# An even layer's recurrence decays grown by doubling products of gates, and its side jobs spread over single k-tiles

## The chip, the cores and the metric

The kernel runs on one core of a Trainium2 chip. The metric is the device time of one launch in microseconds (us), the median of the runs shown. TensorE is PE in the profile (PEld its weight loads), VectorE is DVE, ScalarE is ACT, GpSimd is POOL and SyncE is SP. L498 is line 498 of the kernel before.

## What is computed

One inference step of a trunk with two layers over 128 context tokens and 256 latent tokens, model width 1024. Every layer normalises and modulates its input with shifts, scales and gates that come from a conditioning vector (12,288 modulation columns in all, from `w_ada`). Layer 0, the even one, is what matters here: one input projection feeds a recurrence (4 heads, state 128 x 128, run forwards and backwards) and a windowed attention (8 query heads), and both go through one output projection. Then each layer has a squared-ReLU MLP. Layer 1 has a differential attention. The recurrence, cut to its core:

```python
g_f = log(lb[0] + (1 - lb[0]) * sigmoid(zf))        # log of the forget gate f; the same backwards with zb
k   = 1 - exp(g_f)
cum = cumsum(g_f)                                   # in chunks, along the tokens
decay[t, s] = exp(cum[t] - cum[s])   for s <= t     # the product of the gates after s, up to t
att[t, s]   = sum over k of q[t, k] * k[s, k] * decay[t, s, k]
o = att @ v + (q * exp(cum)) @ state
state = exp(cum[-1]) * state + (k * exp(cum[-1] - cum)).T @ v
```

## The kernel before, in words

All 384 tokens stay in SBUF, features on the 128 partitions (`xT`, 8 k-tiles of 128 x 384). A matrix is streamed in units of 1024 x 256, 1 MB each: SP loads a unit into one of four `raw` buffers, ACT splits off a high part (`wH`, L921), DVE the rest (`wL`, L1337; POOL does both for four units), and TensorE multiplies three passes, high by high, high by low and low by high, into one of two PSUM buffers `G` (L498, L503). The operand has the same two parts, `opH` and `opL`. The even layer has 13 units for its input projection: 0 to 3 the forget gates, 4 and 5 the queries of the recurrence, 6 to 8 query, key and value of the attention, 9 and 10 the recurrence's values, 11 and 12 its output gate. Units 13 to 16 are the output projection. Each unit is 8 k-tiles.

The modulation columns come in 48 tables `ada` of 1 MB each, by the same four buffers: `ada_mm` (L519) multiplies a table with the conditioning vectors into PSUM buffer OB, ACT copies the result (`ada_copy`, L930), TensorE turns it (`ada_turn`, L473) into PSUM buffer TB, and DVE adds it up (`ada`, L1348). A buffer of `raw` is given back when a unit's split or a table's copy is done; SP loads strictly in the order of the list `STREAM`. Tables 0 to 7 are done before unit 0, 8 to 20 one in each unit, 21 to 35 in the tail behind unit 12, 36 to 47 in layer 1.

The recurrence is worked in 7 levels of halves (blocks of 2, 4, ... 128 tokens) and two groups of 6 tiles, as 16 steps `hg0` to `hg15`. At a level, queries of one half meet keys of the other, each decayed to the border between them. Before, DVE sums the logs of the gates along the tokens (`scans`, L1434). For each step POOL subtracts the sum at the border (`hg_args`, L1761 to L1764), ACT exponentiates (`hg_exps`, L1018), DVE multiplies by queries and keys (`hg_muls`, L1470 and L1474), TensorE multiplies six pairs into PSUM buffer SC (`hg`, L576), and DVE picks the level's entries out of SC into `att` (`hg_pick`, L1481), which frees SC. The attention's 12 blocks `swa` use the same SC for scores: TensorE (L604), DVE's maximum (L1504), ACT's exponentials (L1033), DVE's division (L1497), TensorE's turns into TB (L473), ACT's copies (L1026), TensorE's values into OB (L624), ACT's copy (L1028). `tile` does the pairs of tiles and the final states, `hgO` and `hgN` a head's output and its norm.

Every engine runs its instructions in the order in which its block is written, so the lists `EVEN_SIDE` and `EVEN_TAIL` (a place per half unit, and the tail) set the order on all four engines. On ACT and DVE, what empties unit u out of `G` and splits unit u + 2 is written behind the jobs of unit u's halves, and ahead of those of unit u + 1.

Of the kernel before, what the change touches and what calls it, by code (L numbers as in the profile page):

```python
# [20 lines left out]
F32 = mybir.dt.float32  # L21
# [8 lines left out]
P = 128  # L30
# [4 lines left out]
UC = 256  # L35
# [31 lines left out]
def high_count(u):  # L67
# [7 lines left out]
EVEN_SIDE = {(6, 1): ["hg0"], (7, 0): ["hg1"], (7, 1): ["hg2"], (8, 0): ["hg3"], (8, 1): ["hg4"],  # L75
             (9, 0): ["hg5", "tq"]}
for _n in range(7):
    EVEN_SIDE[((19 + _n) // 2, (19 + _n) % 2)] = ["tk"] * (_n == 0) + [f"hg{6 + _n}", f"swa{_n}"]
EVEN_TAIL = ["swa7", "hg13", "swa8", "hg14", "swa9", "hg15", "swa10", "swa11", "swa12", "swa13", "pre", "tile"]
TAIL_ADA = 21  # L80
EVEN_JOBS = [j for n in range(2 * 13) for j in EVEN_SIDE.get((n // 2, n % 2), [])] + EVEN_TAIL
# [15 lines left out]
def psum_uses():  # L97
# [7 lines left out]
    def swa(s):  # L105
        if s >= 2:
            tb.extend([f"swaP{s - 2}.0", f"swaP{s - 2}.1"])
            ob.append(f"swaO{s - 2}")
        if s < N_SWA:
            sc.append(f"swa{s}")  # L110

    def even_jobs(jobs):
        for name in jobs:
            kind, i = job(name)
            if kind == "hg":
                sc.append(name)
            elif kind == "tq":
                tb.extend([f"tq{j}" for j in range(4)])
            elif kind == "tk":
                tb.append("tk")  # L120
            elif kind == "tile":
                sc.append("att8")
                tb.extend(["kf_turned", "kb_turned"])
                ob.extend(["state_f", "state_b"])
            elif kind == "swa":
                swa(i)

    for u in range(13):
        ob.append(f"ada{8 + u}")
        even_jobs(EVEN_SIDE.get((u, 0), []))  # L130
        even_jobs(EVEN_SIDE.get((u, 1), []))
        tb.append(f"ada{8 + u}")
    def tail_ada(a):
        if a > TAIL_ADA:
            tb.append(f"ada{a - 1}")
        if a < 36:
            ob.append(f"ada{a}")

    for n, name in enumerate(EVEN_TAIL):
        even_jobs([name])  # L140
        tail_ada(TAIL_ADA + n)
    for h in range(H_A):
        ob.append(f"hgO{h}")
        if h:
            tb.append(f"hgN{h - 1}")
        tail_ada(33 + h)
    tb.append("hgN3")
# [56 lines left out]
def side_jobs(u, half):  # L204

    jobs = EVEN_SIDE.get((u, half), [])
    return [j for j in jobs if j.startswith("hg")], [j for j in jobs if not j.startswith("hg")]


def step_backbone_kernel(nc, t):  # L210
    ctx = ExitStack()
    with ctx:
# [28 lines left out]
        def arena(parts):  # L241
# [8 lines left out]
        (X, hq, kk, E, vtok, att, qout, kout, vout, qT, kT, PB, PT, obuf, S0, swaK, swaV, ropeE, masks,  # L250
         wmask, idbf) = arena([
            ("X", [P, 2, 12, 129], F32),
            ("hq", [P, 12, P], F32),
            ("kk", [P, 2, 12, P], F32),
            ("E", [P, 2, 2048], F32),
# [58 lines left out]
        tot = small[:, 78:86].rearrange("p (d h) -> p d h", d=2)  # L314
# [5 lines left out]
        adat = small[:, 96:100].rearrange("p (i c) -> p i c", c=2)  # L320

# [8 lines left out]
        def swa_sq(u):  # L330
# [24 lines left out]
        sig_set, f_set, logf_set, k_set, scans_done, silu_sig = (  # L355
            sem(n) for n in ("sig_set", "f_set", "logf_set", "k_set", "scans_done", "silu_sig"))
        hg_arg, hg_exp, hg_mul = sem("hg_arg"), sem("hg_exp"), sem("hg_mul")
        tile_arg, tile_exp, tile_mul, s0_set = (sem(n) for n in ("tile_arg", "tile_exp", "tile_mul", "s0_set"))
# [7 lines left out]
        ro_rstd, ro_set = sem("ro_rstd"), sem("ro_set")  # L366
# [98 lines left out]
        def _(pe):  # L465
# [9 lines left out]
            def gemm_half(u, half, *args, **kw):  # L475
                gemm_tiles(u, 4 * half, 4 * half + 4, *args, **kw)

            def gemm_tiles(u, n0, n1, form, moving, ready=None, order=range(KT), g=0, middle={}):
# [10 lines left out]
                for n in range(n0, n1):  # L489
# [18 lines left out]
                    if n % 4 in middle:  # L508
                        middle[n % 4]()
# [82 lines left out]
            def swa(s):  # L592

                if s >= 2:
                    swa_turn(s - 2, 0)
                if s < N_SWA:
                    ti, pair = s // 4, s % 4
                    lo, hi = keys_of(ti)
                    take("sc", f"swa{s}")
                    pe.wait_ge(tb_free, TB_USE["tk"] + 1)  # L600
                    for hh in range(2):
# [1339 lines left out]
```

## Time and profile before

| | us |
|---|---|
| median of 3 runs (lowest, highest) | 1221.4 (1219.9, 1223.15) |
| span of the profiled execution | 1220.1 |
| its own device time | not listed apart from the span |
| even layer: unit 0 begins | 46.84 |
| unit 6 begins | 115.94 |
| tail behind unit 12 | about 252.5 to 307.2 |
| second half of unit 13 | 350.64 to 357.3 |
| first MLP begins | 396.27 |

A row of the timeline has the start, the duration, the engine, the line, the operation, what it writes and reads, and in brackets the idle time ahead of it with what ended that. Durations of TensorE overlap, so its pace is read from one start to the next. Windows give busy time per engine in a stretch, and the granted clock as a share of full speed.

### The profile page before, as it was taken

To read this page: it belongs to the slowest core of one execution; us is meant where nothing else is said; L and a number is where in the kernel's file an instruction comes from. 1 tells how busy PE (TensorE), PEld (TensorE's weight loads), DVE (VectorE), ACT (ScalarE), POOL (GpSimd) and SP (SyncE) were. 2 spreads that over 40 slices of the span, in tenths; PEclk is the share of its full clock that TensorE was granted. 3 is DMA by queue.
4 is the path that set the end of the run, shared out by engine and by line. 5 is a ranking of instruction groups with operands and counts; after the bars stand their busy time and mean duration, and the time that the engine had idled before them with its cause. 6 is when DMAs were issued, how large, how long until landed. Compare 5 with 4: busy or idle time off the path is not lost.

```text
span 1220.1 us, 17080 instructions
## 1 busy us (share of the span) xinstructions
PE 1092.3 (90%) x6938; PEld 988.5 (81%) x6938; DVE 590.0 (48%) x872; ACT 473.9 (39%) x738; POOL 228.2 (19%) x205
## 2 busy tenths in 40 slices
PE   6599878889776999999999698999786999999998
PEld 2389867655666999999999587787576999999997
DVE  1655757754335544444343725556546443434432
ACT  3355434444432423324242435545632433333241
POOL 0403575401113100001010333113003101000010
PEclk9699989999989999999999899999887999999999
DMA  9756442437542343434434264353212244334321
GB/s 322 251 176 207 139 138 74 138 109 231 162 140 75 101 131 110 138 104 136 138 104 138 73 208 133 119 172 105 91 41 97 75 133 135 117 127 138 104 69 52
DMA packets 157089, 160.23 MB, mean 131 GB/s; under 512 B 3626, under 2 KB 155716, under 8 KB 157028
## 3 DMA queue, kind: packets, MB, share of 16 engines
q1 hardware_dynamic: 155028, 156.50, 39.6%
q0 software_dynamic: 528, 1.70, 0.4%
q10 hardware_dynamic: 1472, 1.18, 0.3%
q8 instruction: 43, 0.70, 0.2%
q14 instruction: 18, 0.15, 0.0%
HBM read 156.09 MB, written 3.28 MB: 131 GB/s over the span
## 4 chain that ended last, share of the span: by engine, by line
PE 76%; DVE 11%; ACT 7%; issue 4%; POOL 2%; DMA 0%; SPq 0%; DVEq 0%; ACTq 0%
PE G L498 54%; PE G L503 7%; PE TB L473 3%; PE OB L519 2%; PE SC L537 2%; ACT wH L921 1%; DVE nbuf L1372 1%; PE OB L822 1%; PE SC L576 1%; DVE E L1474 1%; DVE wL L1337 1%; DVE opL L1380 1%; DVE E L1470 1%; PE OB L624 1%; PE TB L519 1%
## 5 line engine op out<-in xcount | busy, mean ns | idle before, releaser
L498 PE MATMUL G<-opH,wH 128*128 128x384 f32 x768 | 269.1, 350 | 31.2 <-DVE opL L1380 25.7
L498 PE MATMUL G<-opL,wH 128*128 128x384 f32 x768 | 262.5, 342 | 0.0
L498 PE MATMUL G<-opH,wL 128*128 128x384 f32 x768 | 262.2, 341 | 0.0
L921 ACT ACTIVATE wH<-raw 128x2048 fp32r<-128x2048 f32 x93 | 177.6, 1910 | 208.7 <-PE G L498 208.7
L1337 DVE TENSOR_TENSOR wL<-raw,wH 128x2048 fp32r<-128x2048 f32 x93 | 214.8, 2310 | 55.4 <-ACT wH L921 53.7
L498 PEld LDWEIGHTS G<-opH,wH 128*128 128x128 f32 x768 | 148.7, 194 | 40.4 <-issue 25.0
L498 PE MATMUL G<-hidH,wH 128*128 128x384 f32 x512 | 175.6, 343 | 0.0
L498 PE MATMUL G<-hidL,wH 128*128 128x384 f32 x512 | 173.6, 339 | 0.0
L498 PE MATMUL G<-hidH,wL 128*128 128x384 f32 x512 | 173.6, 339 | 0.0
L498 PEld LDWEIGHTS G<-opL,wH 128*128 128x128 f32 x768 | 148.8, 194 | 1.2
L498 PEld LDWEIGHTS G<-opH,wL 128*128 128x128 f32 x768 | 148.5, 193 | 0.0
L1391 DVE SCALAR_TENSOR_TENSOR xT<-G,mods,xT 128x128 f32<-128x128 f32 (+1 forms) x160 | 55.7, 410 | 165.4 <-PE G L498 165.4
L503 PE MATMUL G<-wH,opH 128*128 128x256 f32 x408 | 123.1, 302 | 7.7 <-DVE opL L1380 7.7
L1848 POOL TENSOR_TENSOR relu<-relu 128x768 f32<-128x768 f32 x32 | 47.0, 1468 | 435.7 <-ACT relu L1183 435.7
L503 PE MATMUL G<-wH,opL 128*128 128x256 f32 x408 | 116.7, 286 | 0.0
L503 PE MATMUL G<-wL,opH 128*128 128x256 f32 x408 | 116.6, 286 | 0.0
L1605 DVE TENSOR_TENSOR hidL<-relu,hidH 128x768 fp32r<-128x768 f32 x32 | 30.7, 958 | 165.7 <-POOL relu L1848 165.7
L498 PEld LDWEIGHTS G<-hidL,wH 128*128 128x128 f32 x512 | 96.2, 188 | 0.7
L498 PEld LDWEIGHTS G<-hidH,wH 128*128 128x128 f32 x512 | 96.2, 188 | 0.7
L498 PEld LDWEIGHTS G<-hidH,wL 128*128 128x128 f32 x512 | 96.2, 188 | 0.0
L503 PEld LDWEIGHTS G<-wH,opH 128*128 128x128 f32 x408 | 79.5, 195 | 15.3 <-issue 14.5
L1183 ACT ACTIVATE relu<-G 128x768 f32<-128x768 f32 x32 | 26.0, 812 | 159.2 <-PE G L498 159.2
(232 smaller groups left out, 1406.2 us busy)
## 6 DMA issues: line engine op xcount, KB each, us to landing
raw<-in_w_mlp SPq DMA_DIRECT2D x64, 1024.0 KB, 5.2
raw<-in_w_ada SPq DMA_DIRECT2D x48, 1024.0 KB, 6.3
raw<-in_w_in_even SPq DMA_DIRECT2D x13, 1024.0 KB, 5.4
raw<-in_w_in_odd SPq DMA_DIRECT2D x12, 1024.0 KB, 5.0
raw<-in_w_out_even SPq DMA_DIRECT2D x4, 1024.0 KB, 5.2
raw<-in_w_out_odd SPq DMA_DIRECT2D x4, 1024.0 KB, 5.0
xin<-in_x_sample SPq DMA_DIRECT2D x1, 1024.0 KB, 6.2
out_y_sample<-yout SPq DMA_DIRECT2D x1, 768.0 KB, 4.0
```

What stands on the lines that cost most here:

```text
L473: return pe.transpose(out, src, ident[0:n, 0:n])
L498: mm = pe.matmul(G[:, s, 512 * m:512 * m + NTOK], w[:, s, k, P * m:P * m + P], a[:, k, :], start=first and q == 0, stop=last and q == 2)
L503: mm = pe.matmul(G[:, s, UC * tt:UC * tt + UC], a[:, k, P * tt:P * tt + P], w[:, s, k, :], start=first and q == 0 and tt != 1, stop=last a ...
L519: mm = pe.matmul(out[32 * j:32 * j + 32, 0:UC], cst[:, k, :], raw[:, pos % RAW, k, :], start=k < 4, stop=k >= 4, skip_group_check=True, ti ...
L537: mm = pe.matmul(SC[:, 0:NTOK], ones[:, :], nbuf[:, k % 2, :], start=k == 0, stop=k == KT - 1)
L576: mm = pe.matmul(SC[:, P * m:P * m + P], E[:, grp, 1024 + P * m:1024 + P * m + P], q, start=True, stop=True, skip_group_check=True)
L921: act.activation(wH[:, u % 2, :, :], raw[:, pos % RAW, :, :], ACT.Copy).then_inc(w_high, 1)
L1183: act.activation(r.rearrange("p (m n) -> p m n", m=2), G[:, u % 2, :].rearrange("p (m n) -> p m n", m=2)[:, :, 0:NTOK], ACT.Relu).then_inc ...
L1337: dve.tensor_tensor(wL[:, u % 2, :, :], raw[:, pos % RAW, :, :], wH[:, u % 2, :, :].bitcast(F32), ALU.subtract).then_inc(w_split, 1)
L1391: ins = dve.scalar_tensor_tensor(xT[:, k, a:b], G[:, u % 2, 512 * m + a:512 * m + b], mods[:, layer, KT * gate + k, c:c + 1], xT[:, k, a:b ...
L1605: dve.tensor_tensor(hidL[:, 2 * i:2 * i + 2, :].rearrange("p a b -> p (a b)"), relu2[:, u % 2, :], hidH[:, 2 * i:2 * i + 2, :].rearrange(" ...
L1848: pool.tensor_tensor(relu2[:, u % 2, :], relu[:, u % 2, :], relu[:, u % 2, :], ALU.mult).then_inc(relu2_set, 1)
```

## The change

The gates f stay as they are, and no logs, sums or exponentials are taken of them. POOL multiplies neighbours: products over 2, 4, ... 128 tokens (`spans`, seven products per direction, in `F`, `T37` and parts of `vtok` and `obuf` that are still unused). Queries `Qx` and keys `Kx` are kept per direction and grow in place: from level to level DVE multiplies one half of each by the span of the other half (`hg_grow`, four products of 384 elements per step). TensorE reads a step's queries straight out of the two `Qx` in alternating runs (`joined`), and ACT copies the two halves of the keys together into `hq` (`hg_mix`, two copies per step). The first two steps are the diagonal, from `hq` and the sum of the two keys. At the end `Qx`, `Kx` and the last span are what `tile` and `states` used to exponentiate.

`EVEN_SIDE` and `EVEN_TAIL` are replaced by `EVEN_SLOTS`: a job's place is behind one k-tile (8u + n), on TensorE, and in the same order on ACT and DVE, where a unit's jobs still stand ahead of what empties that unit. Tables 8 to 35 are spread two to a unit (0 to 4) and three to a unit (5 to 10), the product behind k-tiles 0, 3, 5 and the turn one k-tile later; `STREAM` follows. The steps stand at slots 50, 53, 55, 57 ... 81, the attention at 76 to 104, `tile` at 84, states at 90, heads at 91 to 101. Behind unit 12 only the values of the last attention block are left. The gate of unit 12 and the split of unit 14 come behind the attention's operand parts on ACT and DVE.

```diff
+def adas_of(u):
+    if u < 5:
+        return [8 + 2 * u, 9 + 2 * u]
+    return [18 + 3 * (u - 5) + j for j in range(3)] if u < 11 else []
...
-for _u in range(2, 15):
-    STREAM += [("a", 6 + _u), ("u", _u)]
-STREAM += [("a", a) for a in range(21, 36)]
-STREAM += [("u", _u) for _u in range(15, U_ODD + 2)]
+for _u in range(11):
+    STREAM += [("a", _a) for _a in adas_of(_u)] + [("u", _u + 2)]
+STREAM += [("u", _u) for _u in range(13, U_ODD + 2)]
...
+def even_slots():
+    at = {}
+    def put(slot, name):
+        at.setdefault((slot // 8, slot % 8), []).append(name)
+    for i in range(N_HG):
+        put([50, 53][i] if i < 2 else 55 + 2 * (i - 2), f"hg{i}")
+    put(74, "tq")
+    put(76, "tk")
+    for s in range(N_SWA + 3):
+        if s >= 2:
+            put(76 + 2 * s, f"swaA{s}")
+        if s < N_SWA + 2:
+            put(77 + 2 * s, f"swaB{s}")
+    put(84, "tile")
+    put(90, "state")
+    for h in range(H_A):
+        put((91, 93, 97, 99)[h], f"hgO{h}")
+        put((93, 95, 99, 101)[h], f"hgN{h}")
+    for u in range(13):
+        for j, a in enumerate(adas_of(u)):
+            put(8 * u + (0, 3, 5)[j], f"ada{a}")
+            put(8 * u + (1, 4, 6)[j], f"adt{a}")
+    return at
...
             def hg(i):
-                grp, lev = i % 2, i // 2
+                grp, lev = i % 2, i // 2 - 1
                 take("sc", f"hg{i}")
-                pe.wait_ge(hg_mul, i + 1)
+                if lev < 0:
+                    pe.wait_ge(hg_set, i + 1)
+                else:
+                    pe.wait_ge(mix_set, i - 1)
                 for m in range(6):
-                    q = hq[:, 6 * grp + m, :] if lev == LEVELS else E[:, grp, P * m:P * m + P]
-                    mm = pe.matmul(SC[:, P * m:P * m + P], E[:, grp, 1024 + P * m:1024 + P * m + P], q,
-                                   start=True, stop=True, skip_group_check=True)
+                    n = 6 * grp + m
+                    k, q = (att[:, n, :], hq[:, n, :]) if lev < 0 else (hq[:, n, :], joined(Qx, n, 2 ** lev))
+                    mm = pe.matmul(SC[:, P * m:P * m + P], k, q, start=True, stop=True, skip_group_check=True)
...
             for u in range(13):
                 form = "tok" if u in Q_SWA + KV_SWA + V_A else "fm"
-                for half in range(2):
-                    steps, others = side_jobs(u, half)
-                    gemm_half(u, half, form, (opH, opL), op_ready(0) if u == 0 else None,
-                              middle={2: lambda: even_jobs(steps)})
-                    if half == 0:
-                        ada_mm(8 + u)
-                    even_jobs(others)
-                ada_turn(8 + u)
+                gemm_tiles(u, 0, KT, form, (opH, opL), op_ready(0) if u == 0 else None,
+                           middle={n: lambda n=n: even_jobs(EVEN_SLOTS.get((u, n), [])) for n in range(8)})
+            even_jobs(EVEN_TAIL)
...
+            def hg_mix(i):
+                if not 2 <= i < N_HG:
+                    return
+                grp, hf = i % 2, 2 ** (i // 2 - 1)
+                full("sc", f"hg{i - 2}")
+                act.wait_ge(hg_set, i - 1)
+                for h in range(2):
+                    dst, src = (x.rearrange("p a (c h j) -> p (a c) h j", h=2, j=hf)[:, :, h, :]
+                                for x in (hq[:, 6 * grp:6 * grp + 6, :], Kx[:, h, 6 * grp:6 * grp + 6, :]))
+                    ins = act.activation(dst, src, ACT.Copy)
+                ins.then_inc(mix_set, 1)
...
             for u in range(13):
...
+                even_jobs(EVEN_JOBS[u])
                 if u in Z_F + Z_B:
                     gates(u)
...
-                even_jobs(others1)
-                split(u + 2)
+                if u < 12:
+                    split(u + 2)
...
+            even_jobs(EVEN_TAIL)
+            act.wait_ge(gemm_done, GATE[1] + 1)
+            act.wait_ge(ob_free, OB_USE[f"swaO{N_SWA - 1}"] + 1)
+            for k in range(4):
+                act.activation(opH[:, 4 + k, :], obuf[:, k, :], ACT.Copy).then_inc(oph_set, 1)
+            gate_sig(GATE[1])
+            split(14)
...
+            def hg_grow(i):
+                grp, lev = i % 2, i // 2 - 1
+                if lev < 0:
+                    return
+                if i == 4:
+                    dve.wait_ge(span_set, 2)
+                if i >= 4:
+                    dve.wait_ge(hg_set, i - 1)
+                hf = 2 ** lev
+                for d in range(2):
+                    span = spans_of[lev][:, d, 6 * grp:6 * grp + 6, :].rearrange("p a (c h) -> p (a c) h", h=2)
+                    for x, half in ((Qx[:, 1 - d], 1 - d), (Kx[:, d], d)):
+                        v = x[:, 6 * grp:6 * grp + 6, :].rearrange("p a (c h j) -> p (a c) h j", h=2, j=hf)[:, :, half, :]
+                        ins = dve.tensor_tensor(v, v, span[:, :, 1 - half:2 - half].broadcast_to([P, 6 * P // (2 * hf), hf]),
+                                                ALU.mult)
+                ins.then_inc(hg_set, 1)
...
+            def spans(d):
+                for lev in range(LEVELS):
+                    x = spans_of[lev][:, d, :, :].rearrange("p m (c h) -> p m c h", h=2)
+                    ins = pool.tensor_tensor(spans_of[lev + 1][:, d, :, :], x[:, :, :, 0], x[:, :, :, 1], ALU.mult)
+                    if lev < LEVELS - 1:
+                        settle(ins)
+                ins.then_inc(span_set, 1)
```

## Rows read from the trace of the kernel before

**Rows 1.** The page: busy us, share of the span, instructions.

```profile
PE 1092.3 (90%) x6938; PEld 988.5 (81%) x6938; DVE 590.0 (48%) x872; ACT 473.9 (39%) x738; POOL 228.2 (19%) x205
```

**Rows 2.** Windows: stretch, length, busy us per engine, PEclk, DMA share, GB/s.

```profile
46.84:67.07 20.23, 14.32 (x66) 12.10 (x67) 16.73 (x26) 5.07 (x13) 9.77 (x2) 0.63 0.53 169
...
67.07:76.85 9.78, 9.78 (x70) 8.91 (x68) 5.97 (x11) 5.53 (x6) 0.83 (x1) 1.00 0.24 70
...
67.07:115.94 48.87, 48.87 (x333) 44.54 (x332) 27.35 (x48) 26.90 (x29) 11.71 (x12) 1.00 0.59 187
115.94:206.22 90.28, 73.79 (x595) 66.59 (x594) 61.86 (x72) 39.49 (x56) 53.15 (x57) 0.94 0.43 137
206.22:252.50 46.28, 39.96 (x238) 30.63 (x237) 32.93 (x63) 22.73 (x46) 17.15 (x13) 0.96 0.28 92
252.50:307.20 54.70, 47.93 (x393) 28.98 (x391) 26.73 (x77) 23.50 (x67) 3.75 (x2) 0.97 0.60 194
307.20:350.64 43.44, 32.60 (x247) 26.48 (x243) 13.98 (x29) 18.63 (x37) 3.29 (x2) 0.94 0.48 157
...
350.64:357.31 6.67, 6.67 (x24) 6.35 (x24) 1.35 (x3) 0.03 (x1) 3.54 (x7) 0.64 0.46 176
```

**Rows 3.** Waits, 57 to 350.6: total us, times, longest.

```profile
PE SC L576 <- DVE E L1474: 10.1, 5, 3.3
...
PE SC L604 <- DVE att L1481: 5.5, 3, 2.0
```

**Rows 4.** Timeline of TensorE, units 0, 1, 10 and 12.

```profile
53.35 0.52 PE L498 MATMUL G<-opH,wL 128*128 128x384 f32 x1
...
71.44 1.07 PE L519 MATMUL OB<-raw,cst 128*32 128x256 f32 x16
72.44 0.44 PE L498 MATMUL G<-opH,wH 128*128 128x384 f32 x1
...
76.71 0.38 PE L473 MATMUL TB<-ident,adarow 128*128 128x128 f32 x2
...
201.22 1.60 PE L576 MATMUL SC<-E 128*128 128x128 f32 x12 [1.30 <-ACT nbuf L1033]
202.58 0.36 PE L503 MATMUL G<-wH,opH 128*128 128x256 f32 x1
...
247.69 0.91 PE L604 MATMUL SC<-kT,qT 64*128 64x384 f32 x2
...
252.54 0.44 PE L473 MATMUL TB<-ident,adarow 128*128 128x128 f32 x2
```

**Rows 5.** Timeline of ACT, end of unit 0 and begin of unit 1.

```profile
62.38 0.80 ACT L958 ACTIVATE opH<-nbuf,mods 128x128 fp32r<-128x128 f32 x2 [0.64 <-DVE nbuf L1372]
...
67.13 0.81 ACT L993 ACTIVATE kk<-G 128x768 f32<-128x768 f32 x1 [3.68 <-PE G L498]
...
69.70 1.90 ACT L921 ACTIVATE wH<-raw 128x2048 fp32r<-128x2048 f32 x1
```

**Rows 6.** Timeline of DVE, units 1, 6 and 7.

```profile
71.63 2.29 DVE L1337 TENSOR_TENSOR wL<-raw,wH 128x2048 fp32r<-128x2048 f32 x1
...
122.71 0.95 DVE L1470 TENSOR_TENSOR E<-E,hq 128x768 f32<-128x768 f32 x1
123.57 1.02 DVE L1474 TENSOR_TENSOR E<-E,kk 128x384 f32<-128x384 f32 x2
...
135.16 1.04 DVE L1481 COPY_PREDICATED att<-masks,SC 128x768 f32<-128x768 uint8 x1
136.09 2.05 DVE L1470 TENSOR_TENSOR E<-E,hq 128x768 f32<-128x768 f32 x1
138.06 2.40 DVE L1474 TENSOR_TENSOR E<-E,kk 128x384 f32<-128x384 f32 x2
```

**Rows 7.** Timeline of POOL, rotary products of unit 6.

```profile
136.02 1.30 POOL L1773 TENSOR_TENSOR PT<-PB,ropeE 128x512 f32<-128x512 f32 x1
137.27 1.99 POOL L1774 TENSOR_TENSOR qout<-PB,ropeE 128x512 f32<-128x512 f32 x1
```

**Rows 8.** The page, DMA issues: count, KB each, median us to landing.

```profile
raw<-in_w_ada SPq DMA_DIRECT2D x48, 1024.0 KB, 6.3
```

More of the change, by code:

```diff
@@ L74 @@
 N_SWA = 12
[L75 to L81, printed above, removed]
+def even_slots():
[21 more added lines that the diff above has]
+    return at
+EVEN_SLOTS = even_slots()
+EVEN_TAIL = EVEN_SLOTS.pop((13, 0))
+EVEN_JOBS = [[name for n in range(8) for name in EVEN_SLOTS.get((u, n), [])] for u in range(13)]
 N_DIFF = 3 * H_C
@@ L103, in psum_uses @@
         ob.append(f"ada{k}")
[L105 to L110, printed above, removed]
     def even_jobs(jobs):
@@ new lines, in swa_scores @@
+            def swa_scores(s):
+                ti, pair = s // 4, s % 4
+                lo, hi = keys_of(ti)
+                take("sc", f"swa{s}")
+                pe.wait_ge(tb_free, TB_USE["tk"] + 1)
+                for hh in range(2):
+                    h = 2 * pair + hh
+                    b0 = 64 * (h // 4)
+                    mm = pe.matmul(SC[:, 512 * hh:512 * hh + hi - lo], qT[b0:b0 + 64, h % 4, P * ti:P * ti + P],
+                                   kT[b0:b0 + 64, lo:hi], start=True, stop=ti == 0, skip_group_check=True)
+                    if ti:
+                        off = 512 * hh + (P if ti == 1 else 0)
+                        mm = pe.matmul(SC[:, off:off + P], idbf[:, :], wmask[:, ti - 1, :], start=False,
+                                       stop=True, skip_group_check=True)
+                mm.then_inc(sc_full, 1)
@@ new lines, in swa_values @@
+            def swa_values(b):
+                ti, pair = b // 4, b % 4
+                take("ob", f"swaO{b}")
+                kv = HD * (2 * pair // 4)
+                vals = [vout[:, 0, kv:kv + HD]] if ti == 0 else \
+                    [vout[:, 1, kv:kv + HD], vout[:, 2, kv:kv + HD], swaV[:, kv:kv + HD]]
+                for hh in range(2):
+                    pe.wait_ge(tb_free, TB_USE[f"swaP{b}.{hh}"] + 1)
+                    for n, v in enumerate(vals):
+                        mm = pe.matmul(OB[64 * hh:64 * hh + 64, 0:P], v, PT[:, NTOK * hh + P * n:NTOK * hh + P * n + P],
+                                       start=n == 0, stop=n == len(vals) - 1, skip_group_check=True)
+                mm.then_inc(ob_full, 1)
@@ new lines, in swa_out, with swa_exps @@
+            def swa_out(b):
+                full("ob", f"swaO{b}")
+                act.activation(obuf[:, b % 4, P * (b // 4):P * (b // 4) + P], OB[:, 0:P], ACT.Copy).then_inc(ob_free, 1)
+            def swa_exps(s):
+                nk = P if s // 4 == 0 else NTOK
+                act.wait_ge(negm_set, s + 1)
+                for hh in range(2):
+                    ins = act.activation(swa_probs(s)[:, hh, 0:nk], SC[:, 512 * hh:512 * hh + nk], ACT.Exp,
+                                         bias=negm[:, hh:hh + 1], scale=HD ** -0.5,
+                                         accum_out=ssum[:, s % 2, hh:hh + 1])
+                ins.then_inc(sc_free, 1)
+                act.activation(esink[:, s % 2, :], dsink, ACT.Exp).then_inc(exp_set, 1)
@@ new lines, in swa_share @@
+            def swa_share(b):
+                nk = P if b // 4 == 0 else NTOK
+                dve.wait_ge(exp_set, b + 1)
+                if b >= 2:
+                    dve.wait_ge(tb_full, TB_USE[f"swaP{b - 2}.1"] + 1)
+                settle(dve.tensor_tensor(den, ssum[:, b % 2, :], esink[:, b % 2, :], ALU.add))
+                settle(dve.reciprocal(rden[:, b % 2, :], den))
+                for hh in range(2):
+                    p = swa_probs(b)[:, hh, 0:nk]
+                    ins = dve.tensor_scalar(p, p, rden[:, b % 2, hh:hh + 1], None, ALU.mult)
+                ins.then_inc(p_set, 1)
```

599 lines of the change are left out of this document (226 added, 373 removed).

## The prediction, made before the result

> **What bounds the kernel now.** I read the page first, for the engines' shares [rows 1]: TensorE is busy 90% of the span, DVE, the next of the computing engines, under half. The change touches only the even layer, so the stretches of that layer come next [rows 2]. There TensorE runs without a gap from 67.07 to 115.94, then is idle for 16.5 us of 90.3, 6.3 of 46.3, 6.8 of 54.7 and 10.8 of 43.4. The waits say on what: the decay products on DVE, and the copy of picked scores that frees the one score buffer SC [rows 3]. So the layer is bound by TensorE's own sequence plus some 45 us of waits behind ACT and DVE, and the sum has to ask of each moved job what stands ahead of it in those two queues. The sum runs from unit 0's start at 46.84 to the end of out unit 13's second half at 357.3 [rows 2]; what follows there (residual, norm, MLP) is unchanged. The profiled span is 1220.1; the page gives no separate time for that execution. The runs' median is 1221.4, so 1.3 lies around the span, and I add the difference to the median.
>
> **Prices at full clock** [rows 4]. Four k-tiles take 4.27 us (72.44 to 76.71), so 1.07 each; a product with a modulation table ("table") takes 1.00, its turn 0.14; one hg step (six score products) 1.36. A latent attention block, 247.69 to 252.54 with 0.9 of waiting in it, costs 4.4 with its first turn; a context block 1.95 (estimate: its score, turns and values are 128 wide, not 384). One latent block per two k-tiles is 6.5 us of TensorE.
>
> **Unit 0, +7.0 us.** Now one table is multiplied after k-tile 3. In the change the first stands behind k-tile 0 and its turn behind k-tile 1. The turn needs ACT's copy of it, and on ACT that copy is queued behind all of `shift(0)`, whose last instruction ends at 63.18 [rows 5]. TensorE, which has two k-tiles done by 53.9 [rows 4], so waits until 63.5, where it now has more than four. Left are six k-tiles, a table and two turns, 63.5 + 0.55 + 6.4 + 1.14, and a start at the low clock: the half unit after the idle stretch at 350.64 took 6.67 at a granted 0.64 instead of 4.27 [rows 2, 4], so 2.4. Unit 1 starts at 74.0, not 67.07.
>
> **Units 1 to 5, +15.7 us.** The same queue: ACT first empties the unit just finished and splits a weight block, 67.13 to 71.5 [rows 5], 4.45 us into the next unit, and only then copies the table of k-tile 0 (0.4). TensorE reaches that table's turn after 1.07 + 1.0 + 1.07 = 3.14 and waits 1.73. Today it is turned a half unit after its product and nothing waits. A unit with two tables is 8 x 1.07 + 2 x 1.14 + 1.73 = 12.55 against 9.78 today (67.07 to 76.85) [rows 2, 4]; four of them +11.1. Unit 5 has three tables and a DVE queue longer by the three first products (0.95 each [rows 6]), 14.4: +4.6. What goes: 24 scans and the logs, which lie beside TensorE here and cost nothing now. The added span products on POOL (14, about 9 us in all, an estimate from its 1.30 for 512 elements [rows 7]) run where POOL is idle: nothing, and if they were late only the fifth hg step would see it, 30 us later. SP's queue: two or three tables stand ahead of each weight unit in the ring of four. A table's load waits for a split that ends on DVE 6.8 us into the unit before (73.9 less 67.07 [rows 6]), and is needed 6.8 us after that; the median load of a table took 6.3 to land [rows 8]. I take 0; an issue that queues behind another could cost up to 1 us in each of four units.
>
> **Units 6 to 10, +37.7 us.** TensorE's work: 40 k-tiles, 15 tables, 16 hg steps, the q and k turns, six attention scores with their turns and values, the tile products: 101 us. One hg step costs DVE a pick of 0.94 and four products of 384 elements at 0.5 [rows 6], 3.0; with a split of 2.2, a norm and a scale of 0.95 each per unit, DVE has 16 to 17 us of work in a unit where TensorE has 17.7: nearly level, so each hand-over shows. Removed: the exponentials on ACT and the subtractions on POOL, which lie ahead of the products now; added: a mixing copy on ACT (two of 384, 0.9). Waits: unit 6, 1.6 (table turn). Units 7 and 8, 3.2 each: SC is freed late, because DVE first does norm, split and scale, and a table's copy stands on ACT behind a mix that waits for DVE's products, slowed by the rotary work on POOL. Beside POOL's rotary products two of DVE's took 2.40 instead of 1.02, and one of 768 elements 2.05 instead of 0.95 [rows 6, 7]; I take 1.2 per product, so a step's four take 4.8. Bounds are 2.0 and 6. Unit 9, 10.1: the q turns need buffer TB, held by a table that DVE takes up only after a pick and four such products (5.8); the rest is two scores behind picks (1.05 each) and a table copy behind an attention exponential (1.5). Unit 10, 9.0: first scores of the block behind split, pick and growth. Sum 101 + 27 = 128 against 90.3.
>
> By the Trainium skill, page SBUF — State Buffer, section Who interferes with whom, a VectorE instruction with two SBUF inputs and a GpSimd one that reads SBUF exclude each other, the loser blocking for the winner's whole instruction; the trace agrees in direction (2.40 against 1.02). With each product behind one rotary instruction of up to 2.0 us [rows 7], a step would take some 9 instead of 4.8 (an estimate by that page), and the sum would be about 6 us more.
>
> **Units 11 and 12, +27.5.** Work 61: 16 k-tiles, the rest of the attention, states, heads. Waits 12.9: at each unit's start ACT does the last exponential, empties the unit and splits (up to 8 us in unit 12, where the gate's three instructions come on top), while TensorE has 4.7 of work until a turn needs ACT's copy: 2.5 and 4.0; the rest are heads' reads and values sharing OB. The chain from a score over maximum and exponential to the freed SC is shorter than a block's 6.5 and stays covered. Sum 73.8 against 46.3.
>
> **The tail, -54.7 and -32.5.** The stretch 252.50 to 307.20 goes whole. 307.20 to 357.3 becomes twelve k-tiles (12.8), a wait of 1.4 for the last attention part and 3.3 for unit 14's weights, whose split now stands behind the last gate on ACT: 17.6 instead of 50.1.
>
> **Sum.** 7.0 + 15.7 + 37.7 + 27.5 - 54.7 - 32.5 = +0.7. Two terms are not in it. A consumer starts about 0.25 after TensorE issues its next instruction (the hg products at 201.22 to 202.82, the next matmul at 202.58 [rows 4]); some 14 hand-overs on the path, +3. And the granted clock: it is 0.94 to 0.97 in the stretches with such waits [rows 2], and 90 us that now lie without a gap or in the tail become such stretches; between 0 and 8, I take 3. **+6.7: 1228.** Removed work thus buys little, because what it hid was not on the path: the same TensorE work stays, and about 45 us of waits give way to about 60.
>
> **Rivals.** (a) *The waits in units 7 to 12 dissolve* (45 us with the tail's 4.7 in my sum). DVE nearly balances TensorE, so a few tenths less per step let it run ahead. For it: products alone take 0.5, ACT and POOL are relieved, and today's run of hg steps waits chiefly on contended ones [rows 3]. Against: tables and turns queued behind unit-end work stay. With two thirds gone, -30: 1198; with half, 1206. It decides once a step costs DVE under 3 us also beside POOL. (b) *The terms cancel*: 1217.8 to 1225, no more is needed than 4 us off the added terms. (c) *More low clock and strided reads*. TensorE pauses every second k-tile; if 50 us from unit 6 on are granted as unit 0 is, 0.63 and not 0.95 [rows 2], a third of them is lost, 16 us: 1244. The step's joined operands are read in runs of 1, 2, 4 ...; no row shows that: nothing, or at most a second 1.36 in the first two of 14. On the clock the Trainium skill (TensorE: Matmul & The Clock Gate, HAM oscillation) says that pauses in feeding TensorE throttle it again; the stretch from 350.64 [rows 2] agrees for one pause. (d) *It doesn't do what it says*: the tail could keep its waits if the heads fall behind; that is part of the forecast's upper side.
>
> **Numbers.** 0.3%, 3.7 us, is about what a measurement of this kernel can tell. Forecast (slower by 4 to 18 us) 0.42, (c) beyond that 0.10, (b) 0.20, (a) 0.28. Predicted 1228. The range 1206 to 1243 takes in half of (a) and most of (c), leaving out under 0.2. The forecast's own range is 1225 to 1240. Faster 0.28, same 0.20, slower 0.52.
>
> **What would show it.** Right: unit 0's pause from about 53.9 to 63.5, ended by ACT's table copy; 1.7 us at the first table turn of units 1 to 5; unit 6 starting near 139; a pause before the q turns ended by DVE; the 15 tables gone from behind unit 12; first out half near 342. Wrong: no pause in unit 0, or unit 12 ending before 325, which would be (a); a clock under 0.9 in units 6 to 12, (c).

## The result, and the profile after

The changed kernel takes 1231.31 us (median of four runs, 1230.16 to 1243.12), the kernel before 1221.07 on the same chip: the ratio is 1.0105, 95% interval 1.0061 to 1.0148. Slower, as forecast (1228, range 1206 to 1243). The profiled execution of the changed kernel took 1232.43 us with a span of 1230.6. Its line numbers are those of the changed kernel: k-tiles are L534 and L539, turns L509, a table's product L555, its copy on ACT L960.

The page's first line, to be held against [rows 1]:

```profile
PE 1091.5 (89%) x6938; PEld 986.5 (80%) x6938; DVE 566.3 (46%) x862; ACT 458.1 (37%) x742; POOL 174.5 (14%) x160
```

DVE, ACT and POOL lost 24, 16 and 54 us of work, TensorE none, and the span grew by 10.5. The same window before and after, from unit 0's start to the end of unit 13, columns as in [rows 2]:

```profile
46.84:357.31 310.47, 264.15 (x1880) 215.67 (x1880) 180.94 (x313) 136.36 (x246) 102.37 (x94) 0.93 0.48 154
...
44.47:368.10 323.63, 265.48 (x1880) 214.61 (x1880) 157.79 (x303) 120.53 (x250) 50.85 (x54) 0.91 0.47 150
```

TensorE's idle time in it went from 46.3 to 58.2 us and its granted clock from 0.93 to 0.91. So the time went into TensorE's waits and, for a smaller part, its clock. The windows by stage (units 0, 1 to 5, 6 to 8, 9, 10, 11, 12 with what follows it, out units 13 and 14 up to the end of unit 13):

```profile
44.47:71.45 26.98, 15.60 (x84) 12.46 (x85) 17.99 (x30) 5.46 (x14) 11.70 (x6) 0.62 0.62 199
71.45:137.89 66.44, 58.82 (x439) 47.54 (x439) 25.16 (x39) 25.64 (x31) 14.83 (x18) 1.00 0.70 225
137.89:199.46 61.57, 57.31 (x512) 49.86 (x511) 45.83 (x71) 23.89 (x44) 14.48 (x14) 0.97 0.72 230
199.46:235.33 35.87, 26.07 (x202) 21.66 (x200) 18.98 (x36) 11.28 (x28) 4.24 (x7) 0.86 0.43 138
235.33:272.51 37.18, 28.07 (x204) 20.40 (x203) 16.16 (x51) 12.12 (x39) 2.05 (x2) 0.91 0.35 114
272.51:310.34 37.83, 32.72 (x195) 23.93 (x194) 12.69 (x35) 16.34 (x42) 0.00 (x0) 0.95 0.13 42
310.34:350.43 40.09, 32.28 (x187) 24.80 (x185) 13.67 (x33) 19.35 (x46) 0.00 (x0) 0.87 0.09 27
350.43:368.10 17.67, 14.61 (x72) 13.97 (x72) 7.32 (x11) 6.44 (x10) 3.55 (x7) 0.90 0.37 128
```

Unit 0 takes 26.98 us instead of 20.23, units 1 to 5 66.44 instead of 48.87, units 6 to 10 134.6 instead of 90.3; the two long stretches behind unit 12 are gone, and the whole comes out 10.8 us later (368.10 against 357.3). From unit 9 up to unit 13 the granted clock is 0.86 to 0.95, where [rows 2] had 0.94 to 0.97. Where TensorE waits first, and its longest wait in unit 12, on its timeline:

```profile
61.71 0.69 PE L509 MATMUL TB<-ident,adarow 128*128 128x128 f32 x2 [10.61 <-ACT adarow L960]
...
76.44 0.44 PE L509 MATMUL TB<-ident,adarow 128*128 128x128 f32 x2 [1.53 <-ACT adarow L960]
...
209.86 0.87 PE L509 MATMUL TB<-ident,qout 128*128 128x128 f32 x3 [4.20 <-DVE small L1370]
...
318.89 0.90 PE L509 MATMUL TB<-ident,PB 128*128 128x128 f32 x3 [3.82 <-ACT PT L1040]
```

ACT's timeline at the end of unit 0 shows what stands ahead of the second of these turns, in the order of the queue: gate, weight split, then the copy.

```profile
71.65 0.81 ACT L1020 ACTIVATE F<-G 128x768 f32<-128x768 f32 x1 [4.19 <-PE G L534]
72.50 0.94 ACT L1023 ACTIVATE F<-F,ones 128x768 f32<-128x768 f32 x1
73.46 0.84 ACT L1024 ACTIVATE F<-F 128x768 f32<-128x768 f32 x1
74.22 1.90 ACT L951 ACTIVATE wH<-raw 128x2048 fp32r<-128x2048 f32 x1
76.02 0.36 ACT L960 ACTIVATE adarow<-OB 128x256 f32<-128x256 f32 x1
```

And the waits of units 9 to 12, the largest groups (total, times, longest):

```profile
PE TB L509 <- ACT PT L1040: 7.6, 4, 3.8
PE TB L509 <- DVE small L1370: 6.1, 2, 4.2
PE SC L640 <- DVE att L1485: 4.9, 3, 2.7
PE OB L659 <- ACT Kx L1090: 2.4, 3, 0.9
```

### The profile page after: what moved, and what is told of

Same layout as the page of the kernel before. It is cut to its first block, busy times and chain, and to the rows that moved or that the text cites. A ratio compares the mean times of both kernels' runs of the same rounds, so it can differ in the third digit from the quotient of the medians.

```text
span 1230.6 us, 17050 instructions
## 1 busy us (share of the span) xinstructions
PE 1091.5 (89%) x6938; PEld 986.5 (80%) x6938; DVE 566.3 (46%) x862; ACT 458.1 (37%) x742; POOL 174.5 (14%) x160
## 4 chain that ended last, share of the span: by engine, by line
PE 76%; DVE 9%; ACT 9%; issue 4%; DMA 1%; SPq 0%; DVEq 0%; ACTq 0%
PE G L534 53%; PE G L539 9%; PE TB L509 3%; ACT wH L951 2%; PE OB L555 2%; PE SC L573 2%; PE SC L616 1%; PE SC L640 1%; DVE nbuf L1394 1%; PE OB L852 1%; DVE opL L1402 1%; DVE wL L1359 1%; DVE Kx L1503 1%; DMA raw<-in_w_ada 1%; PE OB L659 1%
## 5 line engine op out<-in xcount | busy, mean ns | idle before, releaser
L534 PE MATMUL G<-opH,wH 128*128 128x384 f32 x768 | 270.1, 352 | 26.9 <-DVE opL L1402 19.3
L534 PE MATMUL G<-opL,wH 128*128 128x384 f32 x768 | 262.1, 341 | 0.0
L534 PE MATMUL G<-opH,wL 128*128 128x384 f32 x768 | 261.8, 341 | 0.0
L534 PEld LDWEIGHTS G<-opH,wH 128*128 128x128 f32 x768 | 148.4, 193 | 37.4 <-issue 29.1
L534 PE MATMUL G<-hidH,wH 128*128 128x384 f32 x512 | 175.6, 343 | 0.0
L534 PE MATMUL G<-hidL,wH 128*128 128x384 f32 x512 | 173.7, 339 | 0.0
L534 PE MATMUL G<-hidH,wL 128*128 128x384 f32 x512 | 173.6, 339 | 0.0
L534 PEld LDWEIGHTS G<-opL,wH 128*128 128x128 f32 x768 | 148.6, 194 | 1.1
L534 PEld LDWEIGHTS G<-opH,wL 128*128 128x128 f32 x768 | 148.2, 193 | 0.0
L539 PE MATMUL G<-wH,opH 128*128 128x256 f32 x408 | 125.5, 308 | 7.7 <-DVE opL L1402 7.7
L539 PE MATMUL G<-wH,opL 128*128 128x256 f32 x408 | 117.4, 288 | 0.0
L539 PE MATMUL G<-wL,opH 128*128 128x256 f32 x408 | 117.3, 287 | 0.0
L534 PEld LDWEIGHTS G<-hidL,wH 128*128 128x128 f32 x512 | 96.2, 188 | 0.7
L534 PEld LDWEIGHTS G<-hidH,wH 128*128 128x128 f32 x512 | 96.2, 188 | 0.7
L534 PEld LDWEIGHTS G<-hidH,wL 128*128 128x128 f32 x512 | 96.2, 188 | 0.0
L539 PEld LDWEIGHTS G<-wH,opH 128*128 128x128 f32 x408 | 79.8, 195 | 20.2 <-issue 19.0
```

Source lines behind the costliest of these rows:

```text
L534: mm = pe.matmul(G[:, s, 512 * m:512 * m + NTOK], w[:, s, k, P * m:P * m + P], a[:, k, :], start=first and q == 0, stop=last and q == 2)
L539: mm = pe.matmul(G[:, s, UC * tt:UC * tt + UC], a[:, k, P * tt:P * tt + P], w[:, s, k, :], start=first and q == 0 and tt != 1, stop=last a ...
```

## The experiments

**First, the turn waits one by one.** Three kernels take away the waits that the forecast had placed, each in its own way.

Unit 0 alone:

```
-            put(8 * u + (0, 3, 5)[j], f"ada{a}")
-            put(8 * u + (1, 4, 6)[j], f"adt{a}")
+            put(8 * u + ((3, 6) if u == 0 else (0, 3, 5))[j], f"ada{a}")
+            put(8 * u + ((6, 7) if u == 0 else (1, 4, 6))[j], f"adt{a}")
```

> Only unit 0's two tables move: products behind k-tiles 3 and 6, turns behind 6 and 7, not 0/3 and 1/4. Theory (the first turn waits for ACT's copy, which is queued behind the whole of shift(0)): TensorE uses the wait for k-tiles, the 10.6 us pause before the first turn shrinks to a few tenths spread over k-tiles, unit 1 starts near 68.3 and not 71.65, and the run is 3 us shorter, about 1228. Rival (unit 0 is bound by the operand chain on DVE and ACT and by the low clock, whatever stands between its k-tiles): unit 1 still starts at 71 to 72, 1231.

Measured 1234.27 us (seven runs, 1225.21 to 1237.48), ratio to before 1.0085 (1.0053 to 1.0117). Windows of unit 0 and of unit 10:

```profile
44.42:66.19 21.77, 17.59 (x84) 13.77 (x85) 17.64 (x28) 5.46 (x14) 12.57 (x7) 0.71 0.72 235
...
230.12:273.70 43.58, 35.23 (x204) 24.27 (x203) 16.15 (x51) 12.27 (x39) 2.05 (x2) 0.73 0.30 97
```

The theory holds where it was aimed: the pause before the first turn is gone and unit 0 is 5.2 us shorter (21.77 against 26.98); what TensorE still waits there, 2.23 and 1.94, is for DVE's operand parts, as the rival had it. Yet the profiled run is no faster: unit 10, in which nothing was edited, took 43.58 at a clock of 0.73 instead of 37.18 at 0.91. The total (1228 or 1231 expected) is inconclusive; the gain in unit 0 is not.

The first turn two k-tiles later, in units 1 to 10:

```
-            put(8 * u + (1, 4, 6)[j], f"adt{a}")
+            put(8 * u + ((3, 4, 6) if u else (1, 4, 6))[j], f"adt{a}")
```

> The first table's turn moves from behind k-tile 1 to behind k-tile 3 in units 1 to 10; products, tables and everything else stay; in unit 9 the q turns now come ahead of that table's turn. Theory (a turn waits because ACT's copy stands behind the unit's end work, 4.85 us into the next unit): the 1.5 us waits of units 1 to 4 and 6, the 2.0 of unit 7 and the 4.2 of unit 9 go; units 1 to 4 last 11.4 and not 12.95; 6.1 + 0.4 + 1.5 + 2.0 + 3 = 13 us less, and 1 to 3 more by the clock: about 1217. Rival (from unit 6 on DVE is the bound and each pause comes back at the next hand-over): only units 1 to 5 gain, 6.5 us: 1225.

Measured 1230.75 us, ratio 1.0080 (1.0050 to 1.0111); neither 1217 nor 1225 came. Units 1 and 3 last 11.20 instead of 12.95, as the theory has it; units 2 and 4 take 12.86 and 11.88, unit 5 14.63, unit 8 23.8 instead of 19.25, unit 9 30.5 instead of 35.9. Two rows of TensorE, the first turn of unit 1 without a wait and the first table of unit 5:

```profile
79.24 0.38 PE L509 MATMUL TB<-ident,adarow 128*128 128x128 f32 x2
...
124.01 1.07 PE L555 MATMUL OB<-raw,cst 128*32 128x256 f32 x16 [1.80 <-DMA raw<-in_w_ada]
```

and the waits from unit 1 to unit 8:

```profile
PE TB L509 <- DVE small L1370: 7.5, 4, 3.4
PE OB L555 <- DMA raw<-in_w_ada: 3.4, 2, 1.8
PE SC L616 <- DVE att L1485: 1.4, 2, 1.0
```

The wait moved on. With shorter units the loads (two or three tables and a weight block a unit, 1 MB each) came late in units 2 and 5, by 1.59 and 1.80, and from unit 6 on the turn now stands behind DVE's pick and products instead of behind ACT. The rival, that DVE is the bound from unit 6 on, was nearer, and even units 1 to 5 gained 4.7 (61.77 for 66.44) instead of 6.5.

Only ACT's order, no slot:

```
-                even_jobs(EVEN_JOBS[u])
+                even_jobs([j for n, j in enumerate(EVEN_JOBS[u]) if n or not 1 <= u <= 10])
...
+                if u < 10:
+                    even_jobs(EVEN_JOBS[u + 1][:1])
                 if u < 12:
                     split(u + 2)
```

> No slot changes; on ACT alone, the first job of the next unit (mostly the first table's copy) goes ahead of the weight split instead of behind it, units 1 to 10. Theory (queue order on ACT is what TensorE waits for, not the distance of the slots): copy after evacuation, about 2.6 to 3.0 us into the unit, turn wait 0 to 0.3 instead of 1.5 in units 1 to 4 and 6 and less than 1 in unit 7; unit 9's 4.2 (behind DVE) stays: 8 us less, 1223. Rival (the slots are too close whatever the queue, or the split 0.4 later is felt by the next unit): less than 3 us, 1229.

Measured 1232.75 us, ratio 1.0098 (1.0073 to 1.0123). ACT and TensorE at the begin of unit 1:

```profile
73.73 0.37 ACT L960 ACTIVATE adarow<-OB 128x256 f32<-128x256 f32 x1
73.99 1.91 ACT L951 ACTIVATE wH<-raw 128x2048 fp32r<-128x2048 f32 x1
...
74.26 0.38 PE L509 MATMUL TB<-ident,adarow 128*128 128x128 f32 x2
```

The turn follows with no wait, so it was the queue and not the slot; units 1 and 3 last 11.23. Units 2 and 5 take 14.57 and 16.33, with 3.7 us of waits for table loads in units 1 to 5. In sum nothing, again: neither 1223 nor 1229 came.

**Then the two halves of the change.** The new decays stay, the placing goes back: score steps behind k-tiles 2 and 6, one table a unit, the other 15 behind unit 12.

```
-        put([50, 53][i] if i < 2 else 55 + 2 * (i - 2), f"hg{i}")
+    for i in range(13):
+        put(54 + 4 * i, f"hg{i}")
...
+        put(8 * u + 3, f"ada{8 + u}")
+        put(8 * u + 7, f"adt{8 + u}")
```

> The recurrence is the new one (span products, grown decays, mixing copy), the placing the old: one table a unit (product behind k-tile 3, turn at the end), score steps behind k-tiles 2 and 6 from unit 6 on, 15 tables, last steps, tile and heads behind unit 12 as before. Theory (the new decays relieve ACT, DVE and POOL and by themselves gain what the exponentials were waited for; the new placing loses more): the 10.1 + 2.7 + 0.9 + 2.4 us of waits for exponentials and their products mostly go, 5 to 15 us less than before: 1206 to 1216. Rival (the new decays themselves cost, by the products' contention with the rotary work and the chain pick, growth, mix): as before or slower, 1221 to 1228, and then the new placing alone is worth little either way.

Measured 1233.58 us, 1222.50 to 1235.62, ratio 1.0093 (1.0056 to 1.0130); the profiled execution took 1222.93. As a total neither the theory (1206 to 1216) nor the rival (1221 to 1228) has the median; the windows show both a gain and a loss. Windows of units 6 to 10, of unit 12 with the stretch up to unit 13, and of 20 us in it:

```profile
113.11:187.67 74.56, 70.62 (x592) 65.14 (x590) 49.07 (x77) 32.33 (x61) 15.75 (x21) 0.98 0.52 166
...
209.66:306.27 96.61, 74.84 (x502) 45.84 (x501) 43.58 (x116) 35.74 (x95) 2.05 (x2) 0.84 0.42 136
230.00:250.00 20.00, 16.15 (x61) 8.44 (x61) 8.17 (x20) 7.95 (x21) 0.00 (x0) 0.51 0.18 58
```

Units 6 to 10 take 74.6 us instead of the 90.3 of before, with the same score steps in the same places: that is the decays' gain, 15.7. It is lost from unit 12 on, 96.6 us where before took 79.2 (228.02 to 307.19). One thing of the placing was not as before there: the order inside an attention block was still the new one, both turns ahead of the scores, so the second turn waits for ACT's copy of the first (TB has one buffer):

```profile
230.93 0.90 PE L533 MATMUL TB<-ident,PB 128*128 128x128 f32 x3 [2.50 <-ACT PT L1066]
231.76 1.65 PE L664 MATMUL SC<-kT,qT 64*128 64x384 f32 x2
```

Such waits sum to 9.7 us there, and the two scores at 231.76 take 1.65 where they take 0.91 later at full clock (255.50). The run with the old order inside the block as well:

```
-            put(slot, f"swaA{n}")
-            put(slot, f"swaB{n}")
+            put(slot, f"swb{n}")
...
+                    elif kind == "swb":
+                            swa_turn(i - 2, 0)
+                            swa_scores(i)
+                            swa_turn(i - 2, 1)
+                            swa_values(i - 2)
```

> The kernel of the new decays in the old places (one table a unit, 15 behind unit 12), and now also the old order inside an attention block: turn of the first half, next scores, turn of the second half, values; the earlier run in the old places kept the new order (values one block later, both turns ahead of the scores). Theory (the decays gain some 15 us by unit 11, and what the earlier run lost behind unit 12 was the second turn's wait for the copy of the first, 0.4 to 2.5 us in each of a dozen blocks, and the low clock that followed): unit 12 again starts near 210, the stretch to unit 13 takes 80 to 86 and not 96.6, so unit 13 starts at 290 to 296 and the run takes 1206 to 1212. Rival (behind unit 12 the new decays themselves are slow: score step, pick, growth and mix make a longer loop than the exponentials did): still 94 to 97 there, 1220 to 1224.

Measured **1207.88 us** (1206.10 to 1214.74), ratio 0.990 (0.9868 to 0.9932). Windows of units 6 to 10, of units 11 and 12 with the stretch up to unit 13, and of the same without unit 11:

```profile
112.70:187.41 74.71, 71.42 (x596) 65.51 (x594) 49.21 (x77) 32.41 (x62) 15.74 (x21) 0.98 0.52 166
187.41:286.84 99.43, 85.78 (x610) 59.33 (x610) 56.00 (x148) 45.30 (x121) 2.04 (x2) 0.97 0.45 149
206.71:286.84 80.13, 67.43 (x498) 44.91 (x497) 43.55 (x116) 35.49 (x96) 2.04 (x2) 0.96 0.48 158
```

and all its waits from unit 1 to unit 10:

```profile
PE TB L539 <- ACT qT L1167: 1.7, 3, 0.6
PE SC L670 <- ACT kT L1170: 1.1, 1, 1.1
PE TB L539 <- ACT PT L1080: 0.3, 1, 0.3
```

The theory's numbers came or were bettered: unit 12 at 206.7 (near 210), 80.1 us to unit 13 (80 to 86), unit 13 at 286.8 (290 to 296), and 1207.9. Units 1 to 10 wait 3.1 us in all, where [rows 2] had 16.5. Of the 15.7, some 4.5 are lost again between units 13 and 15, 62.73 us where the kernel before took 58.24 (307.19 to 365.43). **The new decays alone are worth 12 us; the new placing, the order inside a block included, costs 23** (1231.31 less 1207.88; 22 when each is held against the kernel before on its own chip).

**Last, which part of the placing.** The changed kernel, with tables alone moved: 12 in units 0 to 8, 16 in units 9 to 12, one behind every second k-tile and turned where the next is multiplied.

```
+TABLES = sorted([8 * u + 3 for u in range(9)] + [31, 39, 47, 73, 75] + list(range(77, 104, 2)))
...
+    for n, slot in enumerate(TABLES):
+        if n:
+            put(min(slot, TABLES[n - 1] + 4), f"adt{7 + n}")
+        put(slot, f"ada{8 + n}")
```

> From the changed kernel: only tables move. Units 0 to 8 hold 12 of them (one a unit, turned four k-tiles behind its product), units 9 to 12 hold 16, one every second k-tile between the attention's parts, each turned where the next is multiplied. Theory (units 0 to 8 have no waits that a table could fill, so tables there cost their 1.14 us plus the turn waits, while units 9 to 12 wait for attention copies and can be filled): unit 9 starts near 170 instead of 199.5 (6.7 in unit 0, 4.6 + 6.8 of tables, 7.6 + 3.5 of waits less); units 9 to 12 last 151 + 10 x 0.6 = 157; unit 13 starts near 327 instead of 350: 1208. Rival (each copy more on ACT and on the single buffers lengthens the attention's loop, so a table costs 2 us there): unit 13 near 341, 1222.

Measured 1213.24 us (eight runs, 1210.90 to 1215.67), ratio 0.9937 (0.9913 to 0.9961). Windows of units 1 to 5 and of units 9 to 12:

```profile
64.54:117.59 53.05, 53.03 (x386) 46.27 (x384) 24.05 (x33) 24.52 (x27) 14.86 (x18) 1.00 0.70 227
...
172.68:328.25 155.57, 126.88 (x959) 91.33 (x958) 63.99 (x175) 63.75 (x166) 6.30 (x9) 0.97 0.42 137
```

Unit 9 starts at 172.7 (170 expected), unit 13 at 328.3 (327); the total is 5 us above the 1208 expected. Units 9 to 12 take 155.57 us with 16 tables; the changed kernel's take 150.97 (199.46 to 350.43) with six. Ten tables more cost 4.6 us there, 0.46 each, though one is 1.00 to multiply and 0.14 to turn [rows 4]: they stand in part in what were waits (idle time 28.7 and not 31.8 us), and the clock over these units is 0.97 and not 0.90 (150.97 us with 119.14 busy). So 18 us of the placing's 23 (1231.31 less 1213.24) go with where the tables stand; the other 5, by difference alone, lie with score steps, attention and heads among single k-tiles and with the order inside a block. The parts don't simply add: with the tables in the old places that order alone made 26 (1233.58 against 1207.88).

Two more mixtures bound this. Seven of the 15 tables from behind unit 12 into units 6 to 12, in the old places, first with the new and then with the old order in the block:

```
...
+    return [8 + u] if u < 6 else [14 + 2 * (u - 6), 15 + 2 * (u - 6)]
...
```

> From the kernel with the new decays in the old places: seven of the 15 tables behind unit 12 move into units 6 to 12 (a second table multiplied at each unit's end and turned behind k-tile 3 of the next). Theory (a table in those units costs its 1.14, and behind unit 12 it stood beside a loop of score, exponential, turn and copy that is bound by ACT): units 6 to 12 get 8 us longer, the stretch behind unit 12 5 to 8 us shorter, so within 3 us of that kernel run at the same clock, 1222 to 1226. Rival (each table behind unit 12 lengthens the loop through the one buffer OB by its 1.4 and the 0.5 to 1.9 of waiting): 10 to 14 us shorter there, 1216 to 1220.

> As the run before it, and seven of the 15 tables in units 6 to 12 instead of behind unit 12. Theory (a table behind unit 12 costs more than the 1.14 it costs in a unit, as the run with two tables showed with 8.5 us less there for 9 us more before): within 3 us of the run before it. Rival (with the scores between the turns the tables are needed there as filler, and moving them away only adds 8 us to the units): 5 to 8 us slower than the run before it.

Measured 1222.14 us (ratio 1.0000, 0.9976 to 1.0024) and 1210.54 us (0.9922, 0.9894 to 0.9950), the second 2.7 us above the same without the move, inside the intervals: the second theory held. The first did not in its own terms. Its number came (1222 to 1226), but its condition was the same clock, and at a granted clock of 0.956 or 0.957 two executions took 1216.70 and 1216.96, where the kernel without the move took 1222.50 at 0.958 and 1222.93 at 0.955: some 6 us less, 11 in the medians. With the old order units 6 to 11 take 105.66 us instead of 94.0, what follows up to unit 13 86.96 instead of 80.13, but 45.95 instead of 62.73 from there to unit 15, where tile, heads and the last tables are. So with the old order moving these tables neither gains nor loses; with the new order, where more of the stretch behind unit 12 is waits, it gains, less than the rival had it. And a dense mixture, a score step, a table and an attention block in every three k-tiles:

```
+TABLES = [8 * u + 3 for u in range(6)] + list(range(52, 78, 3)) + list(range(81, 104, 3))
...
+        put(50 + 3 * i, f"hg{i}")
...
+        swa(79 + 3 * n, n)
```

> New decays; the old one table a unit up to unit 5; from unit 6 on a period of three k-tiles: a score step, a table (turned where the next one is multiplied), and from unit 9 on an attention block; tile and states in unit 12, the last four blocks, the heads and five tables behind it as each other's filler. Theory (time is set by how much independent work stands between the parts of one block; spread evenly it covers the copies): units 6 to 12 hold 16 score steps, 9 blocks and 17 tables, about 60 + 24 + 40 + 19 = 143 us of TensorE and 10 of waits, so unit 13 starts near 113 + 153 + 25 = 291 instead of 350 and 306, and the run is 10 to 18 us shorter than with the old places: 1204 to 1212. Rival (DVE becomes the bound with a step every three k-tiles, and the pauses bring the low clock): 1220 or more.

Measured 1225.23 us, ratio 1.0027 (1.0006 to 1.0048): the theory (1204 to 1212) missed, and the rival's number (1220 or more) came. Up to unit 11 (at 206.6, where before was at 206.2) it has done 7 tables and 4 score steps more than the kernel before; then it falls back. Windows of units 6 to 10 and of the rest up to unit 13:

```profile
113.33:206.59 93.26, 85.15 (x764) 73.52 (x762) 65.18 (x113) 38.95 (x80) 16.88 (x21) 1.00 0.62 200
206.59:343.06 136.47, 106.23 (x657) 73.11 (x653) 46.62 (x128) 51.99 (x128) 4.03 (x2) 0.85 0.31 99
```

It has both turns ahead of the scores, 9.3 us of waits there for turned probabilities, and a clock of 0.85. So the rival had the low clock right; DVE, its bound, is busy a third of that stretch and is not it. How it would go with the old block order was not tried.

## Why the prediction came out right, and what in it was wrong

**The stages.** Forecast and measured lengths:

| stage | forecast | measured |
|---|---|---|
| unit 0 | 27.2 (20.2 + 7.0) | 26.98 |
| units 1 to 5 | 64.6 (48.9 + 15.7) | 66.44 |
| units 6 to 10 | 128 | 134.6 |
| units 11, 12 and the wait for unit 13 | 73.8 + 1.4 | 77.9 |
| from there to the end of unit 13 | 16.2 | 17.67 |

Split into waits and work (lengths less TensorE's busy time in the windows), the forecast waits came and the forecast work didn't. Idle time as a whole went from 46.3 to 58.2 us, where the last line of the sum had 45 and 60. Idle time in units 6 to 10 is 23.2 us (27 forecast: 4.3 for 8.0 in units 6 to 8, 9.8 for 10.1, of which the named parts make only 9.4, in unit 9, and 9.1 for 9.0 in unit 10), in units 11 and 12 12.9 (12.9). Busy time is 111.5 (101) and 65.0 (61). The work was priced at full clock, and the granted clock over units 6 to 12 is 0.92; 8% of 176 us, 14 us (an estimate), is about what the forecast of the work lacks. So the mis-sized term inside the stages is the clock, taken at 3 us and at most 8.

**Unit 0** was right with its cause: a pause of 10.61 ended by ACT's copy behind the whole shift, and 5.2 us came back when turn and product moved. **Units 1 to 5:** the turn wait is 1.53 (1.73 forecast), from the queue order that the third run reversed. The loads, taken at 0, cost 1.07 in unit 5; when the turn waits went, they cost 3.4 to 3.7, so my bound of up to 4 was the better value. **Units 6 to 10:** the waits came where they were put, the q turns behind table, pick and products (4.20; 5.8 forecast), scores behind picks (1.05 forecast, 2.7 the longest), and what was missed is the clock, 0.86 and 0.91 in units 9 and 10. **Units 11 and 12:** waits for turned probabilities, up to 3.8 (4.0 forecast), and a clock of 0.87 in unit 12. The two terms outside the sum, +3 for hand-overs and +3 for the clock, were about half of what the stages lack: measured from unit 0's start to unit 13's end the stretch is 13.2 us longer than before (323.6 against 310.5), where placed terms give 0.7. The end shows only 10.8, because unit 0 began 2.4 us earlier in this execution.

**The step that failed** is the one that closed the sum: "Removed work thus buys little, because what it hid was not on the path". The runs with the old places show the opposite. The exponentials, subtractions and their hand-overs were on the path of the score steps: without them units 6 to 10 take 74.7 us for 90.3, with hardly a wait (which of them weighed most, no run separates). The same sum was struck for both halves at once, so a gain of 12 and a loss of 23 came out as one small loss; the sign was right, the reason half so. Rival (a), waits that dissolve, is true of the decays; the placing hides it.

**Contention** I had priced as a cause, 1.2 us a product beside rotary work. In the changed kernel the four products of the first growth run ahead of unit 6's rotary work, at 0.55 each; the four of the second run beside it and average 1.25 (1.64, 1.63, 0.87, 0.86). So the price was right, but of the eight growths in units 7 and 8 only this one paid it; one more averages 0.85, the other six 0.55. One of these six has rotary work beside it too, and there POOL pays: its product takes 3.16 instead of 1.27. In the run in the old places the first two growths take the same (0.55, then 1.25), and TensorE waits for neither: with a score step every four k-tiles they are covered. A product and the rotary one beside it, from the timelines of DVE and POOL in the changed kernel:

```profile
164.94 1.64 DVE L1503 TENSOR_TENSOR Qx<-Qx,F 128x384 f32<-128x384 f32 x1
...
164.89 1.27 POOL L1763 TENSOR_TENSOR PT<-PB,ropeE 128x512 f32<-128x512 f32 x1
```

By the Trainium skill, page SBUF — State Buffer, section Who interferes with whom, a blocked instruction waits for the whole of the other; the trace agrees, as this product of DVE begins 0.05 behind the rotary one and ends 0.42 behind its end, and the next, 1.63, ends 0.41 behind the end of the next rotary one.

**The clock** was forecast at 3 us and as rival (c). It fell behind the two longest waits in units 9 to 12, though not as far in sum as (c). Windows of the changed kernel from about the end of each wait:

```profile
209.20:219.20 10.00, 7.60 (x32) 6.43 (x33) 0.67 (x3) 2.79 (x6) 0.94 (x3) 0.50 0.39 126
...
318.40:328.50 10.10, 9.61 (x32) 7.02 (x33) 5.64 (x13) 3.12 (x10) 0.00 (x0) 0.50 0.34 104
```

TensorE was idle for 4.20 up to 209.86 and for 3.82 up to 318.89; in the 10 us from there it is granted 0.50, the lower level of 1.2 GHz, and a turn of three takes 0.90 (318.89), 0.55 at full clock (313.44). By the Trainium skill (TensorE: Matmul & The Clock Gate, HAM oscillation) pauses in feeding TensorE throttle it; the traces agree, here and in the run in the old places with the new block order, which is granted 0.51 over the 20 us from 230 that begin behind a wait of 2.50. These two waits, 8.0 us, were thus paid twice: some 8 us more (an estimate, half of the 17.2 us that TensorE is busy in the two windows) went in the work behind them.

## What to carry to other kernels

A change with two halves is summed twice, once for each half with the other left as it was: here a gain of 12 us and a loss of 23 hid in one number. Work that waits for nothing (tables) is worth most beside work that waits; put early, where TensorE runs without a gap, it costs its full price. A consumer that sits one k-tile behind its producer must be asked what its helper engine does at that moment, and within a block two turns through one buffer want other work between them.

## What the runs showed of the hardware

- **Executions of one kernel differ by their clock.** The old places with the new block order gave 1222.5 and 1222.9 us at a mean granted clock of 0.958 and 0.955, and 1232.8 to 1235.6 at 0.941 to 0.944, on one chip. Gains of 5 us in one unit can't be read from totals here, only from the unit's own window.
- **Operands read in short runs cost.** At a granted clock of 1.00 a score step with operands in one piece takes 1.50, the first two with joined operands, read in runs of one element, 2.15; in runs of two 1.61 to 1.71, from four on 1.50. The forecast took nothing. Timeline of TensorE in the changed kernel:

```profile
150.21 1.50 PE L616 MATMUL SC<-hq,att 128*128 128x128 f32 x12
155.10 2.15 PE L616 MATMUL SC<-Qx,hq 128*128 128x128 f32 x12
```

  The Trainium skill (SBUF — State Buffer, Specifications) asks for at least two accesses in a 16-byte line for full bandwidth; the trace agrees that one is slow, and shows a small cost at two. In all that is about 1.6 us here (an estimate: twice 0.65 and twice 0.1 to 0.2).
- **The ring of four can run dry with two or three tables and a weight block a unit, 1 MB each.** With later turns, units 1 to 5 (11.2 to 14.6 us each, 16 loads, 242 GB/s) had tables up to 1.8 us late; the changed kernel, with the same loads at 225 GB/s, had one 1.07 late, in unit 5 with its three tables; with 13 loads in 53.05 us (227 GB/s) none was late. So the mean rate alone doesn't decide; where the limit lies was not measured.
- **Unit 0 begins between 43.5 and 46.8 us** in eleven profiled executions with the same work ahead of it; a stage is measured from its own start.
